# Small 32x32 operands for the level-by-level triangular inverse, and 512 KB weight loads, in a hybrid decoder layer

**Profiler page.** One profiled execution on the slowest core, in us unless ns is written; L12 is line 12 of the kernel. 1 busy time (PEld: TensorE's weight loads), 2 busy tenths in 40 slices (PEclk: granted clock), 3 DMA queues, 4 the chain that ended last, 5 costly groups with the idle time before them and its releaser, 6 DMA issues.

```text
span 228.3 us, 3854 instructions; the slowest of 8 cores (223.2 to 228.3 us)
## 1 busy us (share of the span) xinstructions
PE 145.1 (64%) x1468; PEld 98.6 (43%) x1468; DVE 131.9 (58%) x424; ACT 54.3 (24%) x131; POOL 52.3 (23%) x70
## 2 busy tenths in 40 slices
PE   8799999999996999999983002653312323333333
PEld 8678898987854668675651001111100101111110
DVE  0351578897995227882259898854454444444462
ACT  2252815235533365662011003000000000000000
POOL 5000000649001000040026760652233350000000
PEclk9999999999999999999999555555555555555555
DMA  6999997999989999989906999999999999999980
GB/s 143 273 323 340 316 335 254 304 300 290 301 254 260 317 301 284 296 301 330 343 14 221 299 280 320 340 342 342 339 342 342 349 337 347 344 336 337 324 345 28
DMA packets 10530, 67.31 MB, mean 295 GB/s; under 512 B 1168, under 2 KB 1808, under 8 KB 3216
## 3 DMA queue, kind: packets, MB, share of 16 engines
q1 hardware_dynamic: 5616, 33.51, 46.6%
q0 software_dynamic: 4896, 33.56, 43.3%
HBM read 66.93 MB, written 0.13 MB: 294 GB/s over the span
## 4 chain that ended last, share of the span: by engine, by line
DMA 35%; PE 34%; DVE 21%; issue 6%; POOL 1%; ACT 1%; SPq 0%; POOLq 0%; DVEq 0%
DMA W<-in_uv,E 30%; PE PS L648 6%; PE PS L695 5%; DMA W<-in_xkv 4%; DVE E L1596 3%; PE PS L957 2%; PE PS L618 2%; PE PS L690 2%; PE PS L640 2%; PE PS L854 2%; PE PS L706 2%; PE PS L931 2%; PE PS L910 2%; PE PS L759 2%; DVE E L1151 1%
## 5 line engine op out<-in xcount | busy, mean ns | idle before, releaser
L957 PE MATMUL PS<-W,E 128*32 128x256 f32 x256 | 30.9, 634 | 71.7 <-DVE E L1582 71.7
L1596 DVE SCALAR_TENSOR_TENSOR E<-W,PS 128x1024 f32<-128x1024 f32 x32 | 38.8, 1220 | 35.5 <-DMA W<-in_uv,E 35.5
L957 PEld LDWEIGHTS PS<-W,E 128*32 128x32 f32 x256 | 9.6, 158 | 92.6 <-DVE E L1582 66.4
L589 POOL DMA_INDIRECT W<-in_uv,E x30 | 28.3, 944 | 36.3 <-PE PS L957 26.9
L1130 ACT ACTIVATE E<-E 128x2 f32<-128x2 f32 x16 | 3.3, 204 | 81.3 <-DVE E L1596 81.3
L511 POOL TENSOR_TENSOR E<-E,MHALF 128x1 f32<-128x1 f32 (+4 forms) x8 | 6.6, 822 | 46.1 <-DVE E L1453 13.2
L690 PE MATMUL PS<-E,W 128*128 128x256 f32 x64 | 15.0, 386 | 0.5 <-ACT E L1082 0.5
L695 PE MATMUL PS<-W,E 128*128 128x256 f32 x64 | 14.9, 383 | 0.2 <-DVE E L1424 0.2
L648 PE MATMUL PS<-E,W 128*128 128x256 f32 x64 | 14.4, 381 | 0.0
L1082 ACT ACTIVATE E<-PS 128x256 f32<-128x256 f32 (+5 forms) x24 | 8.6, 388 | 18.6 <-PE PS L931 8.2
L695 PEld LDWEIGHTS PS<-W,E 128*128 128x128 f32 x64 | 11.9, 190 | 2.2 <-DVE E L1424 0.6
(11 more groups left out here) (277 smaller groups left out, 239.5 us busy)
## 6 DMA issues: line engine op xcount, KB each, us to landing
W<-in_wq SPq DMA_DIRECT2D x8, 1024.0 KB, 6.8
W<-in_own SPq DMA_DIRECT2D x4, 1048.0 KB, 8.0
W<-in_gk SPq DMA_DIRECT2D x4, 1024.0 KB, 20.6
W<-in_w SPq DMA_DIRECT2D x4, 1024.0 KB, 7.3
W<-in_wout SPq DMA_DIRECT2D x4, 1024.0 KB, 7.2
W<-in_kv SPq DMA_DIRECT2D x1, 2048.0 KB, 22.3
W<-in_gq SPq DMA_DIRECT2D x2, 1024.0 KB, 7.6
W<-in_xkv SPq DMA_DIRECT2D x3, 520.0 KB, 9.7
```

What stands on the lines that cost most here:

```text
L589: g.indirect_dma_start(pair(n), None, dram["uv"], bass.IndirectOffsetOnAxis(EROW[:, n:n + 1], 0)).then_inc(row_in[n % RING], 16)
L957: last = mm(b[rows(j), 0:YW], COEFZ[:, n], ring(n, 1)[:, j * YW:(j + 1) * YW], start=n == 0, stop=n == ALL - 1)
L1596: v.scalar_tensor_tensor(four(JUNK[n % 2]), four(ring(n, 0)), 1.0, PS[:, k:k + JJ, 0:YW], ALU.mult, ALU.mult, accum_out=DOTS[:, n:n + 1]). ...
```

**Old kernel.**

- median of 3 runs: 233.63 us (231.62 to 234.77)
- the profiled execution: 230.13 us, span of its slowest core 228.3 us
- busy over the span: PE 64%, DVE 58%, ACT 24%, GpSimd 23%
- the chain that ended last: DMA 35%, of it 30% the gather of expert rows; PE 34%; DVE 21%
- moved by DMA: 67.31 MB at 295 GB/s: 33.51 MB by SP's queue, 33.56 MB gathered
- ACT copies into `TI` (L1038): x20, 8.3 us, mean 414 ns; five sets of four
- PE instructions: 1468 matmuls

**Reference program.**

```python
C = GDN_CHUNK
diff = g[..., :, None] - g[..., None, :]
decay = jnp.where(incl, jnp.exp(jnp.where(incl, diff, 0.0)), 0.0)
kb = k * beta[..., None]
a_mat = jnp.where(strict, jnp.einsum('bhnid,bhnjd->bhnij', kb, k) * decay, 0.0)
m = a_mat + jnp.eye(C, dtype=jnp.float32)
u = lax.linalg.triangular_solve(m, v * beta[..., None], left_side=True, lower=True)
w = lax.linalg.triangular_solve(m, kb * jnp.exp(g)[..., None], left_side=True, lower=True)
...
h = _rmsnorm(x, ffn_norm)          # then PEER: 8 heads, 16 experts each
eidx = jnp.take_along_axis(cidx, top_pos, axis=-1)
act = jax.nn.gelu(jnp.einsum('td,thkd->thk', xb, u_tab[eb]))
out = jnp.einsum('thk,thkd->td', gate * act, v_tab[eb])
```

**Change tried.**

`w32` and `p32` read the 32x32 blocks where they lie in `AM` and in `ITB`: 32 matmuls of 32x32 each, where there were 16 of 64x64. `ADIAG`, its clearing on GpSimd and its eight copies on ACT are gone; the copies into `TI` are made once, after level 4, instead of after each level. The weights `w1`, `gq` and `wout` come in pieces of 512 KB, where they were of 1 MB; `own` and `wq` keep pieces of about 1 MB, and two pieces are under way as before.

```diff
--- before.py
+++ after.py
@@ -165,8 +165,8 @@
         ("kqt",), ("lq",), ("kct",), ("s", 0), ("s", 1), ("r1",), ("r1t",), ("rr", 0), ("s", 2), ("s", 3), ("sc",), ("x",), ("rr", 1), ("xt",),
         ("vtok", 1), ("pcs",), ("og",), ("norm",), ("y", 0), ("y", 1), ("h2t", 0), ("h2t", 1)] + routed
     scalar = lead + [
-        ("kvct", 0), ("kvct", 1), ("inverse", 0), ("vb", 0), ("kvv", 0), ("inverse", 1), ("vb", 1), ("inverse", 2), ("vb", 2),
-        ("own",), ("inverse", 3), ("h1",), ("kt", 0), ("kt", 1), ("h1t",), ("w5",), ("inverse", 4), ("gq",), ("p5",), ("qt",), ("w6",), ("gqt", 1), ("kc",), ("kq",), ("vb", 3),
+        ("kvct", 0), ("kvct", 1), ("vb", 0), ("kvv", 0), ("vb", 1), ("vb", 2),
+        ("own",), ("h1",), ("kt", 0), ("kt", 1), ("h1t",), ("w5",), ("inverse",), ("gq",), ("p5",), ("qt",), ("w6",), ("gqt", 1), ("kc",), ("kq",), ("vb", 3),
         ("s", 0), ("s", 1), ("r1t",), ("s", 2), ("kvv", 1), ("s", 3), ("sc",), ("vtok", 0), ("pt", 0), ("r0",),
         ("pt", 1), ("r0t",), ("pt", 2), ("pt", 3), ("pct",), ("o",), ("ot",), ("h2t",)] + routed
     gpsimd = [("kx", 0), ("kx", 1), ("kk", 1), ("rot", 0), ("rot", 1), ("own",), ("c2k",), ("gqt", 1), ("lq",), ("rr", 0), ("kvv", 1), ("rr", 1), ("og",), ("ss",)]
@@ -194,7 +194,7 @@
 XKV0 = E0 + DC * KV1W - XKV_COLS
 AHEAD = 2
 PIECES, at = {}, 0
-for name, n in (("gk3", 1), ("own", 4), ("w1_0", 2), ("w1_1", 2), ("gq", 2), ("wout", 4),
+for name, n in (("gk3", 1), ("own", 4), ("w1_0", 4), ("w1_1", 4), ("gq", 4), ("wout", 8),
                 ("wq0_0", 2), ("wq0_1", 2), ("wq1_0", 2), ("wq1_1", 2)):
     PIECES[name] = (at, n)
     at += n
@@ -296,7 +296,6 @@
 
         ITB = take(2 * NT * GH * BLK, QP_AT).rearrange("p (k n c) -> p k n c", k=2, c=BLK)
         WB = take(NT * GH * BLK, QP_AT + 2 * NT * GH * BLK).rearrange("p (n c) -> p n c", c=BLK)
-        ADIAG = take(NT * GW, PT_AT).rearrange("p (n m) -> p n m", m=P)
 
         LATE_AT = 2 * D
         W5 = take(NT * GH * BLK, LATE_AT).rearrange("p (n c) -> p n c", c=BLK)
@@ -386,9 +385,9 @@
         ps_free = [sem(f"ps_free{b}") for b in range(BANKS)]
 
         dve_link, pool_link, act_link = sem("dve_link"), sem("pool_link"), sem("act_link")
-        names = ("ones_ready xsq_ready xsum_ready diag_zero ht_ready rstd_ready kcv_ready vscale_ready xf_ready z_zero qp_zero softplus_in softplus_out exp_misc beta_ready g_ready "
+        names = ("ones_ready xsq_ready xsum_ready ht_ready rstd_ready kcv_ready vscale_ready xf_ready z_zero qp_zero softplus_in softplus_out exp_misc beta_ready g_ready "
                  "egs_ready bg_ready eg_ready darg_ready dexp_ready conv_ready silu_ready norms_ready l2_ready "
-                 "ti_init acb_ready inv_zero ti_diag tt_diag tt_off qconv_ready qsilu_ready sqq_ready nq_ready qd_ready nr1_ready rr_ready x1_half ends_ready xk_gain xk_mean "
+                 "ti_init inv_zero ti_diag tt_diag tt_off qconv_ready qsilu_ready sqq_ready nq_ready qd_ready nr1_ready rr_ready x1_half ends_ready xk_gain xk_mean "
                  "xk_rstd kr_ready xq_mean xq_gain xq_rstd xr_ready gate_exp y_ready kc_mean kc_rstd kcr_ready scm_ready "
                  "pc_ready sm_ready p_ready pn_ready pcn_ready z_ready og_mean og_rstd oc_gdn x1_sq x1_rstd h2_ready "
                  "route_in route_exp rows_ready dots_ready gelu_ready "
@@ -514,7 +513,6 @@
             g.memset(QP[:, :, 0:CONV_K - 1], 0.0).then_inc(s["qp_zero"], 1)
             for m in (TI, TT):
                 g.memset(m, 0.0).then_inc(s["inv_zero"], 1)
-            g.memset(ADIAG, 0.0).then_inc(s["diag_zero"], 1)
 
             def run(job):
                 kind, *a = job
@@ -750,20 +748,19 @@
                     transposes(b, [CV[:, 4 + h, T * P:(T + 1) * P] for h in range(GH)])
                 elif kind == "w32":
                     if T == 1:
-                        pe.wait_ge(s["acb_ready"], NT * NBLK)
                         pe.wait_ge(s["ti_init"], NT)
                     else:
                         evacuated(pe, "p32", T - 1)
                     for n in range(NT * GH):
-                        for r in (slice(0, HALF), slice(HALF, P)):
-                            last = mm(b[r, n * BLK:(n + 1) * BLK], ADIAG[r, n, r], ITB[r, 1, n], start=True, stop=True)
+                        for r in map(rows, range(NBLK)):
+                            last = mm(b[r, n * BLK:(n + 1) * BLK], AM[r, n // GH, n % GH, r], ITB[r, 1, n], start=True, stop=True)
                     end(last)
                 elif kind == "p32":
                     evacuated(pe, "w32", T)
-                    pe.wait_ge(s["ti_diag"], NBLK * T)
+                    pe.wait_ge(s["ti_init"], NT + T - 1)
                     for n in range(NT * GH):
-                        for r in (slice(0, HALF), slice(HALF, P)):
-                            last = mm(b[r, n * BLK:(n + 1) * BLK], TIN[r, n, r], WB[r, n], start=True, stop=True)
+                        for r in map(rows, range(NBLK)):
+                            last = mm(b[r, n * BLK:(n + 1) * BLK], ITB[r, 0, n], WB[r, n], start=True, stop=True)
                     end(last)
                 elif kind == "w5":
 
@@ -793,7 +790,7 @@
                     end(last)
                 elif kind == "p6":
                     evacuated(pe, "w6")
-                    pe.wait_ge(s["ti_diag"], NBLK * SMALL)
+                    pe.wait_ge(s["ti_diag"], NBLK)
                     for n in range(NT * GH):
                         last = mm(b[HALF:P, n * HALF:(n + 1) * HALF], W6[0:HALF, n], TI[0:HALF, n // GH, n % GH, 0:HALF],
                                   start=True, stop=True)
@@ -1022,17 +1019,10 @@
                     A(DL[:, T], DL[:, T], ACT.Exp).then_inc(s["dexp_ready"], 1)
                     if T == 1:
                         silu(0)
-                elif kind == "kk":
-
-                    evacuated(act, *job)
-                    act.wait_ge(s["diag_zero"], 1)
-                    for k in range(NBLK):
-                        r = slice(k * BLK, (k + 1) * BLK)
-                        A(ADIAG[r, T * GH:(T + 1) * GH, r], AM[r, T, :, r], ACT.Copy).then_inc(s["acb_ready"], 1)
                 elif kind == "inverse":
 
                     act.wait_ge(s["inv_zero"], 2)
-                    act.wait_ge(s["ti_init"], NT + T)
+                    act.wait_ge(s["ti_init"], NT + SMALL - 1)
                     for k in range(NBLK):
                         r = slice(k * BLK, (k + 1) * BLK)
                         A(TIN[r, :, r], ITB[r, 0], ACT.Copy).then_inc(s["ti_diag"], 1)
```

**Outcome.** New time over old: 1.048, so slower.

The changed kernel takes 243.09 us (median of 4 runs, 242.37 to 244.25) against 233.12 us before: a ratio of 1.048 (95% interval 1.0435 to 1.053), slower by nearly 5%. The profiled execution has a span of 240.6 us on its slowest core, 228.3 before.

What follows compares the result with a forecast made beforehand. After DVE's work ends at 64.7 us, PE sets the pace up to the queries, then the gathers run at the DMA's rate. 233.6 - 0.8 (products) - 0.5 (pause) = 232.3 us, range 229.0 to 235.8.

Steps and rivals of the forecast that it cites:

- one pause of 1.89 us: A stop of PE inside level 4's product, waiting for nothing shown, taken to look like a late fetch of instructions.
- 0.5 us gained: Level 4's product: smaller transfers may shorten its 1.89 us pause, though twice the matmuls need more fetches; 0.5 us counted.
- 0 to 4 us longer: Weight loads in 512 KB pieces, two under way: latency hidden only just, so 10 MB may take that much more.
- this is mostly hidden: Last query weights land near 116 us, their product starts at 116.5, but DVE wants its result only at about 127.
- its sum: Whole kernel: 233.6 us less 0.8 for the products and 0.5 for the pause gives 232.3 us.
- the last weights: The last query weights, issued at 109.3 us and landing near 116; their product's result is wanted at about 127.
- ACT's copies: Inverse levels: about 1.7 us a level, overlapping projection halves on PE and off the chain; dropping them worth about nothing.
- the estimate of 0.8 to 1.15: Time in us of a product of 64 small records, 12 to 18 ns each; five on the path save about 0.8.
- The way named as the strongest to the other side: Smaller pieces cut the rate by a fifth, `h1` and `gq` weights over 4 us late, more fetches: 238 us; chance 0.05.

**Why the prediction was wrong.**

It forecast 232.3 us and no change beyond 2%; the kernel took 243.09 us, against 233.12 before. There are two causes, one for each half of the change: PE runs out of instructions (the new inverse with the old loads is 3.5% slower), and too few bytes of weights are under way (the new loads with the old inverse are 3.6% slower).

**The inverse part: TensorE (PE) runs out of instructions.** The new form doubles the matmul records in each of eight products (32 to 64) and issues them three times as densely (0.75 us for 64, 1.12 us for 32 before). PE then stops at fixed instructions, 125 to 127 matmul records apart, for nothing that its timeline names. Such a place is a border between two blocks of instructions. With the new inverse and the old loads the kernel took 238.6 us (ratio 1.035), with pauses of 7.2 us a core in the mean between 50 and 100 us, against 1.0 before. With the same form and half the matmuls it took 229.6 us (ratio 0.997) with 2.1 us of pauses. With the old form and the number raised by a group of small matmuls ahead of each product it took 240.2 us (ratio 1.048), with 3.8 us of pauses at the same places; the groups' own work and the lower clock make up much of the rest.

What PE waits for stands in the trace of the DMA queues. The instruction queue brings 16,384 bytes at a time, and with the new inverse and the old loads each of the 29 pauses of 0.5 us or more between 50 and 100 us ends 1.2 to 1.5 us after such a packet has landed. The kernel before had six such pauses, which end in the same way.

The prediction saw one pause of 1.89 us, read it as a late fetch, and counted 0.5 us gained for smaller transfers ahead of it. The reading was right, the step from it failed: it counted the fetches as one cost to be shortened, and not how fast PE uses up a block. Before, the block between the borders inside the products `w32` of levels 3 and 4 gave PE 5.9 us of work and the next one 6.9 us (8.5 on one core). A fetch beside the weights takes about as long: with the inverse alone the ends of successive pauses are 6 to 8 us apart, since a packet starts 4.4 us (median) after PE has gone on, takes about 1 us, and PE starts 1.4 us after it. In the new form PE is through the block of level 3 in 3.0 us (from 67.75 to 70.8 us on core 0 of that run), and then waits 3.1 us.

The Trainium skill, "Runtime: NRT & Kernel Launch", section "Instruction fetch mechanics", says that instructions are refilled in 16 KiB blocks of 256 instructions by a DMA, and that the cost of crossing a border is mostly hidden. The blocks agree: the instruction queue moved 0.23 MB in 14 packets, about 16 KB each, and 126 matmul records have as many weight loads beside them. That it is hidden does not hold here; the measured pauses decide.

Why a packet starts so late is shown in part. With the old inverse and only the loads changed, so that 1 MB instead of 2 MB was under way, the next packet started 2.0 us after PE passed the border in level 3, in the mean of the cores (1.2 to 2.8), instead of 3.9 (1.7 to 5.7); on cores 4 to 7 alone it was 2.1 instead of 4.4. There none of the pauses of this kind reached 0.5 us. So the bytes of weights under way delay the fetch, as the prediction supposed; what the rest of the delay is stays open.

**The loads: the direction was right, the size and the hiding wrong.** The prediction said that two pieces of 512 KB cover the latency of a transfer only just, that the 10 MB would take 0 to 4 us longer, and that this is mostly hidden, so its sum has nothing for it. That step failed too. From the first piece of `w1` to the first of the query weights SyncE (SP), which issues the loads, needed 55.9 us (47.9 to 103.8) instead of 38.2 (47.3 to 85.5) on the slowest core, 17.7 us more: a piece of half the size still takes 5 to 6 us to land where 1 MB took 7.3. The loads alone made the kernel take 240.1 us (ratio 1.036). With four pieces of 512 KB under way instead of two, and the new inverse, the rate between 84 and 104 us came back from 230 to 295 GB/s, so the cause is too few bytes under way; the kernel still took 239.9 us, as the inverse part alone is enough for the loss. It was not hidden: in its sum the prediction looked for slack at the last weights only. PE waits for the weights of `h1` and `gq` (2.5 and 3.4 us on the slowest core), which had only 4 to 5 us of slack there before. The query weights, landing at 135 instead of about 116 us, hold up the query products (PE waits 5.7 to 8.6 us for them ahead of the second one) and share the DMA with the first gathers. With `wout` back in 1 MB pieces and all else changed the kernel took 237.7 us.

**Why 3.5% and 3.6% give 4.8% together.** The waits overlap. In the full change the pauses are 4.7 us a core, some of them the wait for `gq`, and the other waits for weights 1.8 us, against 7.2 and none with the inverse alone, and `y` starts at 111.8 us in the mean, no later than with the inverse alone (112.0). What the loads add on top lies behind `y`: 2.3 us up to the first gather and 2.4 us after it, and that is what `wout` in 1 MB pieces gave back. This sharing out is read from the traces.

**A cost not in the sum: the clock.** After some of the pauses of microseconds PE was granted the lower clock level for a while: 32 records of `h1` took up to 3.6 us, at a granted clock of 0.50 to 0.54 (1.2 GHz), instead of 1.93 us at 2.4 GHz. Over `h1` and `gq` that is 10.4 us in the full change against 7.8 before, in the mean of the cores, so 2.6 us.

**What held.** ACT's copies were worth nothing on the path: without them, and with the number of records unchanged, the kernel took 229.6 us against 230.6. A product of 64 small records took 0.75 us, just under the estimate of 0.8 to 1.15. The way named as the strongest to the other side, late `h1` and `gq` weights and more fetches, is what happened; at 238 us it was 5 us short and its chance of 5% far too low.

**What to carry to other kernels.**

Halving the work of a matmul by doubling their number is paid in instructions: where PE already pauses once for nothing shown beside busy weight loads, count the records between such pauses and how long PE takes for them, before making them denser. The DMA queues over a narrow window tell whether a packet of instructions landed just before the pause ended. Pieces under way are to be judged by their bytes together, not by their number: halve the piece, double the pieces under way. And for a slower load, look for slack at every consumer along its queue, not only at the last.

**What was not expected of the hardware.**

- Two changes that cost 3.5% and 3.6% by themselves cost 4.8% together.
- With half the bytes of weights under way the next packet of instructions started 2.0 us after PE had passed a block's border, instead of 3.9.
- Changing the matmul's shape between 32x32 and 64x64 sixteen times made a product of 1.12 us last 3.3 us, with small matmuls that cost 0.36 us when they stood in one group.
- In that run PE's rows show it busy for all of the 3.3 us, and yet the granted clock of the projection behind them was 0.57 (3.43 us for eight records, 1.99 at the higher level).
